# Both heads of a local attention unit weighed in one product, and every fourth unit normalised on GpSimd

**Profile.** The page is one execution under the profiler, slowest core; times in us unless marked ns, Lnnn a source line. Parts: engine busy times, 40 slices in busy tenths (PEclk is TensorE's granted clock), DMA queues, the critical chain, the costliest instruction groups (busy, mean ns, idle before and its releaser), DMA issues. The chain is left out here.

```text
span 1760.8 us, 29433 instructions; the slowest of 8 cores (1728.0 to 1760.8 us)
## 1 busy us (share of the span) xinstructions
PE 1593.2 (90%) x10896; PEld 981.2 (56%) x10896; DVE 1053.9 (60%) x2395; ACT 998.6 (57%) x2151; POOL 367.1 (21%) x352
## 2 busy tenths in 40 slices
PE   4879999999999987999999799999867699999988
PEld 1333444444444454656777577777657466666655
DVE  2645444445443466878899673555546667777735
ACT  3454434545554455878888653433346477777762
POOL 2000000000000004222222001212403355555562
PEclk9887889999999998999999899999978699999999
DMA  9743224232325457789666183534242300000001
GB/s 299 256 116 106 86 61 143 73 130 85 131 72 155 120 136 177 169 189 185 155 131 148 57 232 128 180 105 147 95 155 67 108 1 1 1 1 2 1 8 60
DMA packets 147566, 196.91 MB, mean 112 GB/s; under 512 B 64723, under 2 KB 104547, under 8 KB 141659
## 3 DMA queue, kind: packets, MB, share of 16 engines
q1 hardware_dynamic: 146848, 193.22, 39.1%
q0 software_dynamic: 576, 1.82, 0.4%
HBM read 145.97 MB, written 47.62 MB: 110 GB/s over the span
## 5 line engine op out<-in xcount | busy, mean ns | idle before, releaser
L866 DVE SCALAR_TENSOR_TENSOR pr_x_lo<-hT,mod_x_shift,pr_x_hi 128x512 f16<-128x512 f32 x224 | 169.6, 760 | 260.7 <-ACT pr_x_hi L727 260.1
L727 ACT ACTIVATE pr_x_hi<-hT,mod_x_shift 128x512 f16<-128x512 f32 x224 | 162.1, 733 | 225.2 <-PE pr_ps L645 221.6
L645 PE MATMUL pr_ps<-pr_x_hi,pr_w_hi 128*128 128x512 f16 x672 | 268.3, 399 | 11.4 <-DVE pr_x_lo L866 10.3
L645 PE MATMUL pr_ps<-pr_x_lo,pr_w_hi 128*128 128x512 f16 x672 | 268.0, 399 | 0.0
L645 PE MATMUL pr_ps<-pr_x_hi,pr_w_lo 128*128 128x512 f16 x672 | 267.8, 399 | 0.0
L2367 POOL TENSOR_TENSOR ml_p_lo<-ml_p_f,ml_p_hi 128x592 f16<-128x592 f32 x128 | 167.3, 1308 | 146.1 <-ACT ml_p_f L2333 146.1
L1184 DVE CUSTOM_DVE_ANT_0 lc_biased<-lc_score,lc_table,score_scale 128x385 f32<-128x385 f32 (+3 forms) x248 | 142.0, 573 | 43.7 <-PE lc_score L1101 22.0
L2410 DVE TENSOR_REDUCE ml_peaks<-ml_aux 128x1 f32<-128x512 f32 (+1 forms) x192 | 126.3, 684 | 46.5 <-PE ml_aux L2247 44.4
L1160 ACT ACTIVATE lc_probs<-lc_biased,lc_top 128x385 f32<-128x385 f32 (+3 forms) x256 | 148.2, 579 | 8.3 <-DVE lc_top L1184 6.6
L1154 ACT ACTIVATE lc_probsT<-lc_probsT_ps 128x384 f32<-128x384 f32 (+1 forms) x256 | 120.2, 469 | 45.8 <-PE lc_probsT_ps L1113 42.7
L1133 PE MATMUL lc_out<-lc_probsT,lc_v 128*64 128x64 f32 (+1 forms) x2880 | 141.1, 231 | 0.7 <-issue 0.6
(11 more groups left out here) (338 smaller groups left out, 3365.4 us busy)
## 6 DMA issues: line engine op xcount, KB each, us to landing
late_w<-in_ada_w SPq DMA_DIRECT2D x32, 512.0 KB, 4.0
pr_w_raw<-in_ev_w SPq DMA_DIRECT2D x6, 2048.0 KB, 8.1
lc_k<-na_k_dram SPq DMA_DIRECT2D x16, 512.0 KB, 12.8
lc_v<-na_v_dram SPq DMA_DIRECT2D x64, 128.0 KB, 5.7
o_raw<-mixT SPq DMA_DIRECT2D x32, 256.0 KB, 6.9
region<-in_xT SPq DMA_DIRECT2D x32, 256.0 KB, 5.7
x1T<-x_own SPq DMA_DIRECT2D x32, 256.0 KB, 3.5
mixT<-lc_mixed SPq DMA_DIRECT2D x7, 1024.0 KB, 4.8
```

Source lines behind the costliest of these rows:

```text
L645: last = nc.tensor.matmul(ps[e % BANKS][:, 0:width(n, f)], lhsT, rhs, start=(k == 0 and i == 0), stop=(k == KT - 1 and i == 2))
L727: nc.scalar.activation(hi, src, ACT.Identity, bias=mod.x_shift[:, k]).then_inc(hi_done, 1)
L866: nc.vector.scalar_tensor_tensor(lo, src, mod.x_shift[:, k], hi, ALU.add, ALU.subtract).then_inc(lo_done, 1)
```

**Old kernel.**

- time, median of 3 runs: 1762.65 us
- the profiled execution's own time: 1762.56 us
- its span, slowest core: 1760.8 us
- spans of the 8 cores: 1728.0 to 1760.8 us
- TensorE busy: 1593.2 us, 90% of the span
- VectorE busy: 1053.9 us, 60%
- ScalarE busy: 998.6 us, 57%
- GpSimd busy: 367.1 us, 21%

**Computes.**

```python
def neighbourhood_attention(q, k, v, rpb):          # 8 heads of 64; keys: 8 grid rows x 16 columns
    s = jnp.einsum('brqhd,brkwhd->bhrqkw', qg, kg).astype(jnp.float32) + bias[None]
    p = jax.nn.softmax(s.reshape(b, NA_HEADS, rows, GRID_W, kh * GRID_W), axis=-1)
    o = jnp.einsum('bhrqkw,brkwhd->brqhd', p, vg)
...
def window_gqa(q, k, v, sink, t5_bias):             # 8 query heads, 2 key heads; |i-j| <= 128
    s = jnp.where(jnp.asarray(valid)[None, :, None, None], s + bias[None, None], NEG)
    p = jax.nn.softmax(jnp.concatenate([s, sink_b], axis=-1), axis=-1)[..., :-1].astype(v.dtype)
    o = jnp.einsum('bnhgqk,bnkhd->bnqhgd', p, vb)
...
def even_layer(h, w_in, w_out, rpb, sink, t5_bias):
    o = jnp.concatenate([oa, ob], axis=-1) * jax.nn.silu(gate)
    return o @ w_out
...
def trunk(x, c, ...):
    h = rms_norm(x, norm_g[i]) * (1 + scale) + shift
    out = even_layer(...)   # layer 0; layer 1 is odd_layer: latent attention over all keys
    x = x + gate * out
    return rms_norm(x, final_g)
```

**Modification.** The weighing product of a key block takes the values of both heads (128 columns of weights) and the transposed weights of both heads (128 columns) at once. A unit's result takes 128 columns of PSUM in place of 64; of its four quarters two are used: head 0's values with head 0's weights in the upper rows, head 1's with head 1's in the lower. VectorE multiplies the gate in once per head, 64 rows at a time. GpSimd normalises every unit whose number leaves 1 when divided by 4, and does the table pieces of the next pair, two or three at a time, after these normalisations.

```diff
+    by_pool = lambda i: i % 4 == 1
+    pool_to = lambda i: (i + 3) // 4
+    FIRST_PIECE_AT = 1
...
-    mixed_to = [g + 1 for g in range(UNITS[-1].group + 1)]
+    mixed_to = [2 * (g + 1) for g in range(UNITS[-1].group + 1)]
...
+            def scale_bias(pair, i):
                 pp = pair % PB
-                pool.wait_ge(bias_in[pp], so_far(BIAS, pair) + (MASKS if pp == 0 else 0))
-                if pair == 4:
-                    pool.wait_ge(masks_in, 16 * 2)
-
-                scale = m.table_scale[:, int(pair >= 4):int(pair >= 4) + 1]
-
-                for bias in ([] if pair == 0 else [raw[pp][:, i, o] for i, o in PARTS] if pair < 4 else
-                             [raw_w[pp][:, e] for e in range(2)] + [sink[pp][:]]):
-                    nc.gpsimd.tensor_scalar(bias, bias, scale, None, ALU.mult).then_inc(bias_scaled, 1)
-                if pair:
+                if i == 0:
+                    pool.wait_ge(bias_in[pp], so_far(BIAS, pair) + (MASKS if pp == 0 else 0))
+                bias = raw[pp][:, PARTS[i][0], PARTS[i][1]] if pair < 4 else sink[pp][:] if i == 2 else raw_w[pp][:, i]
+                nc.gpsimd.tensor_scalar(bias, bias, m.table_scale[:, int(pair >= 4):int(pair >= 4) + 1], None, ALU.mult).then_inc(bias_scaled, 1)
...
+            def add_mask(pair, i):
...
+            def normalise(i):
+                at = probs[:, i % (TL + 1), KEY0:KEY0 + UNITS[i].keys]
+                pool.wait_ge(recip_done, i + 1)
+                nc.gpsimd.tensor_scalar(at, at, rtotal[:, i:i + 1], None, ALU.mult).then_inc(pool_made, 1)
+
+            pool.wait_ge(bias_in[0], so_far(BIAS, 0) + MASKS)
+            for i in range(2 * len(PARTS)):
+                add_mask(0, i)
+            for i in range(U):
+                if not by_pool(i):
+                    continue
+                normalise(i)
+                pair, place = UNITS[i].pair + 1, (i - first_of[UNITS[i].pair]) // 4 - FIRST_PIECE_AT
+                if place < 0 or pair == PAIRS:
+                    continue
+                scalings, pieces = (len(PARTS), 3 * len(PARTS)) if pair < 4 else (3, 9)
+                places = NB - FIRST_PIECE_AT
+                for piece in range(-(-place * pieces // places), -(-(place + 1) * pieces // places)):
+                    if piece < scalings:
+                        scale_bias(pair, piece)
+                    else:
+                        add_mask(pair, piece - scalings)
...
-                pe.wait_ge(probs_done, i + 1)
+                if by_pool(i):
+                    pe.wait_ge(pool_made, 1 + pool_to(i))
+                else:
+                    pe.wait_ge(probs_done, i + 1 - pool_to(i))
...
-                    for h in range(2):
-                        rows = slice(h * HD, (h + 1) * HD)
-                        last = nc.tensor.matmul(out_ps[u.group % 2][rows, u.slot * HD:(u.slot + 1) * HD], values[0:n, rows],
-                                                probsT[0:n, i % 2, j * P + h * HD:j * P + (h + 1) * HD], start=(j == 0), stop=(j == u.nk - 1))
+                    last = nc.tensor.matmul(out_ps[u.group % 2][:, u.slot * P:(u.slot + 1) * P], values[0:n],
+                                            probsT[0:n, i % 2, j * P:(j + 1) * P], start=(j == 0), stop=(j == u.nk - 1))
...
             def normalise(i):
+                if by_pool(i):
+                    return
...
-                cols, picked = slice(u.at * BAND, (u.at + 1) * BAND), src[:, 0:BAND]
-                view = lambda x: x[:, cols]
-                if not u.window:
-                    view = lambda x: x[:, cols].rearrange("p (r b c) -> p r b c", r=4, b=4)
-                    picked = picked.rearrange("p (b r c) -> p r b c", b=4, r=4)
-                nc.vector.tensor_tensor(view(mixed[pp]), picked, view(gT[pp]), ALU.mult).then_inc(mixed_done, 1)
+                cols = slice(u.at * BAND, (u.at + 1) * BAND)
+                for h in range(2):
+                    rows = slice(h * HD, (h + 1) * HD)
+                    picked = src[rows].rearrange("p (b h x) -> p h b x", h=2, x=HD)[:, h]
+                    if u.window:
+                        view = lambda x: x[rows, cols].rearrange("p (b x) -> p b x", x=HD)
+                    else:
+                        view = lambda x: x[rows, cols].rearrange("p (r b c) -> p r b c", r=4, b=4)
+                        picked = picked.rearrange("p b (r c) -> p r b c", r=4)
+                    nc.vector.tensor_tensor(view(mixed[pp]), picked, view(gT[pp]), ALU.mult).then_inc(mixed_done, 1)
```

More of the change, by code:

```diff
@@ L970, in local_stage @@
         bias_in = [m.bias_in, sem("bias_in1")]
-        zeroed, cleared, bias_scaled, table_done = sem("zeroed"), sem("cleared"), sem("bias_scaled"), sem("table")
+        pool_made, cleared, bias_scaled, table_done = sem("pool_made"), sem("cleared"), sem("bias_scaled"), sem("table")
         scores_done, biased_done, exp_done = sem("scores"), sem("biased"), sem("exp")
@@ L1043, in _ @@
         def _(pool):
[L1044 to L1047, removed]
+            nc.gpsimd.memset(zero[:], 0.0).then_inc(pool_made, 1)
+            pool.wait_ge(pool_made, 1)
+            def scale_bias(pair, i):
                 pp = pair % PB
-                pool.wait_ge(bias_in[pp], so_far(BIAS, pair) + (MASKS if pp == 0 else 0))
-                if pair == 4:
-                    pool.wait_ge(masks_in, 16 * 2)
-                scale = m.table_scale[:, int(pair >= 4):int(pair >= 4) + 1]
-                for bias in ([] if pair == 0 else [raw[pp][:, i, o] for i, o in PARTS] if pair < 4 else
-                             [raw_w[pp][:, e] for e in range(2)] + [sink[pp][:]]):
-                    nc.gpsimd.tensor_scalar(bias, bias, scale, None, ALU.mult).then_inc(bias_scaled, 1)
-                if pair:
+                if i == 0:
+                    pool.wait_ge(bias_in[pp], so_far(BIAS, pair) + (MASKS if pp == 0 else 0))
+                bias = raw[pp][:, PARTS[i][0], PARTS[i][1]] if pair < 4 else sink[pp][:] if i == 2 else raw_w[pp][:, i]
+                nc.gpsimd.tensor_scalar(bias, bias, m.table_scale[:, int(pair >= 4):int(pair >= 4) + 1], None, ALU.mult).then_inc(bias_scaled, 1)
@@ L1059, in _ @@
+            def add_mask(pair, i):
+                pp = pair % PB
+                if pair and i == 0:
                     pool.wait_ge(bias_scaled, len(PARTS) * min(pair, 3) + 3 * max(pair - 3, 0))
+                before = 12 * pair + i * (1 if pair < 4 else 2)
+                if before:
+                    pool.wait_ge(table_done, before)
                 if pair < 4:
[L1061 to L1066, removed]
-                else:
[L1068 to L1076, removed]
@@ new lines, in add_mask @@
+                    table, mask = ((edge, mask_edge), (inner, mask_inner))[i // len(PARTS)]
+                    part, o = PARTS[i % len(PARTS)]
+                    nc.gpsimd.tensor_tensor(table[pp][:, part, o], mask[:, part, o], raw[pp][:, part, o], ALU.add).then_inc(table_done, 1)
+                else:
+                    if pair == 4 and i == 0:
+                        pool.wait_ge(masks_in, 16 * 2)
+                    e = i // 3
+                    table, mask, c = ((full, mask_window, 0), (head, mask_window, P), (second, mask_second, 0))[i % 3]
+                    nc.gpsimd.tensor_tensor(table[pp][:, e, KEY0:W - c], mask[:, e, c:3 * P], raw_w[pp][:, e, c:3 * P],
+                                            ALU.add).then_inc(table_done, 1)
+                    pool.wait_ge(table_done, before + 1)
+                    nc.gpsimd.tensor_tensor(table[pp][:, e, KEY0 - 1:KEY0], zero[:], sink[pp][:], ALU.add).then_inc(table_done, 1)
```

**Forecast.** TensorE was taken to set the pace in local attention: at most +0.31 us a unit (some 75 us over 256 units), nearly half returned, so about +40 us, the rest nearly cancelling; forecast 1800 us, range 1770 to 1830.

**After the run.** Slower: a run takes 3.8% more time than it did.

| | before | after |
|---|---|---|
| time, median of 10 runs each | 1766.12 us | 1838.74 us |
| ratio, 95% interval | | 1.0383 [1.0319, 1.0447] |
| the profiled execution's span, slowest core | 1760.8 us | 1817.9 us |
| TensorE busy | 1593.2 us | 1636.5 us |
| VectorE busy | 1053.9 us | 1063.1 us |

A forecast was written before the change was run, and what follows sets the result against it.

The forecast's parts named there:

- The main cause, foreseen: Weighing product in local attention: one 128-column product gives up the heads' side-by-side running in the array's halves; about +40 us.
- that term: Weighing product on TensorE: longer stream less savings, +0.16 us a unit, about +40 us.
- the transposition's spacing of 0.13 us: 128-column fp32 transposes start 0.13 us apart; taken as the most that wide weighing records need, at most +0.31 us a unit.
- nearly half of it given back: TensorE: fewer weight loads, fewer shape switches and waiting moments return nearly half of +0.31 us, leaving +0.16 a unit.
- The way to the other side: TensorE's gaps are 64/128-wide switches that vanish and pay for the longer stream; near 1755 us; within 2% 0.32, faster 0.08.
- the rest nearly cancels: Local attention, VectorE and GpSimd: normalisations lost against gate reads gained, GpSimd has idle time; no term in the sum.
- a transposition held back for a microsecond by a table piece: GpSimd: a table piece ahead of a normalisation may delay a TensorE transposition by a microsecond; not added to the sum.
- Loses 64 normalisations and gains 64 gate reads: VectorE: loses 64 of 256 normalisations, gains 64 gate reads of 0.41 us, with fewer elements each; nearly cancels.

**Why the prediction was right in its direction and too low in its size.**

The prediction was 1800 us, 40 above the kernel before, in a range of 1770 to 1830. The measured ratio is 1.0383 [1.0319, 1.0447], some 68 us more. The median of the ten executions, 1838.74 us, lies above the range; the shorter five, 1822.25 to 1827.32 us, lie just inside it.

**The main cause, foreseen.** The kernel is slower above all because the two heads' weighing products, each 64 wide, ran side by side on the two halves of TensorE's array, and one product of 128 columns does not. With the wide product alone (and its gate reads) the kernel took 1.0236 [1.0196, 1.0275] of the time before, about +41 us, and the stage grew by 39.3 us of the 55.2 that the whole change costs. That it is the side-by-side running was shown in the kernel before, by taking the key blocks of one head first and then those of the other: the same records at the same mean length (232 and 233 ns) kept TensorE busy for 163.8 us in place of 129.8 (the weighing of full key blocks), and the kernel lost 1.7% with nothing else changed. The Trainium skill, TensorEngine Tiling (Array Packing), section Key Properties, says that different tiles can execute weight loads and products in parallel; the trace agrees: in the kernel before, the 64-wide records of the two heads start 0.007 us apart and the next two 0.058 us later, so that a half of the array takes one every 0.058 us while the other half does the same. A 128-wide record follows the one before it after 0.11 us, about twice that.

**The size of that term.** The step was: at most +0.31 us a unit by the transposition's spacing of 0.13 us, nearly half of it given back by fewer loads and switches, so +0.16 us a unit and about +40 us. The sum came out near: with the wide product and its gate reads the stage grew by 39.3 us, with one gate read per group by 34.8. That is in part luck. The wide records start 0.11 us apart, not 0.13, and the last of a unit starts 0.56 us after the first where it was 0.35 before, so the stretch is +0.21 us; and the half given back was worked out from no row. The average also hides two cases. In the neighbourhood pairs a unit grew by 0.29 us (1.28 to 1.57), and nothing came back. In the window pairs it grew by 0.07 us with the wide product alone (1.26 to 1.33), since there every product is now 128 wide.

**The way to the other side.** It said that the gaps between TensorE's steps are switches of width that vanish and pay for the longer stream. In a window unit that is so in part: the steps from the last transposition to the weighing and from the last weighing to the score fall from 0.20 to 0.11 us and from 0.15 to 0.11, which pays for some 0.13 of the 0.21 us. In a neighbourhood unit the scores stay 64 wide, and the change of width only moves: the first of these steps falls from 0.20 to 0.11 us, the second grows from 0.05 to 0.20.

**The step that failed: "the rest nearly cancels".** This said that GpSimd and VectorE together cost next to nothing. Of the 55.2 us by which the stage grew, 15.9 came with GpSimd's part and 4.5 with the second gate reads of VectorE. For GpSimd the prediction allowed a transposition held back for a microsecond by a table piece, and put no term in the sum. In the changed kernel TensorE idles 14.1 us ahead of transpositions that GpSimd ends, in seven places, up to 3.5 us in one. The cause is one that the prediction did not look at: not the length of a table piece but the load behind it. GpSimd takes up the next pair's first pieces (three in a neighbourhood pair, two in a window pair) after the sixth unit of a pair, when the load of that pair's bias has only just been issued (it takes 5.3 to 9.8 us to land), and waits for it 30.0 us in all while the next normalisation stands behind that wait. With the pieces started four units later this wait fell to 1.0 us, that of TensorE to 1.4 us, and the stage from 368.1 to 356.4 us. The 11.7 us include what follows a stop: TensorE's granted clock was 0.50 for about 5 us behind the longest, of 3.46 us. With GpSimd's part alone, the products left as they were, the kernel lost 1.7% [1.5, 1.9]; beside the wide product it is worth 15.9 us of the stage.

**VectorE.** "Loses 64 normalisations and gains 64 gate reads" was right in count: its busy time over the span went from 1053.9 to 1063.1 us. But the gate reads are not free. One over half the rows takes as long as one over all of them (418 and 415 ns on average), and without the second one of each group the stage with the wide product was 4.5 us shorter. Handing the normalisations to GpSimd gave nothing back on balance, since with the pieces late the stage was still 4.2 us longer than with VectorE doing them all (356.4 and 352.1).

**What stays open.** The timed ratio stands for some 68 us, the two profiled spans for 57.1 us; the interval of the ratio holds both, and no run says whether anything outside the stage has a share. Nor is it shown what the 4.2 us are that are left of GpSimd's part with the pieces late, or why GpSimd's part costs more without the wide product (26.7 us of stage) than beside it (15.9).

**What to carry to other kernels.**

Two products that use different halves of the array took much less than two products' time when they followed each other here: before such products are joined into one wide product, read from the trace how far apart their records start, and compare that with a wide record of the same type. When an engine is given both work on the critical path and preparations for later, look at what the preparations wait for, loads above all, since the critical work stands behind that wait in the same queue. And a stop of TensorE can cost more than its length: behind two of the stops the granted clock was 0.50 for some microseconds.

**What the runs showed of the hardware.**

The order of otherwise equal products was worth 1.7% of a whole kernel. With the two halves of the array in turn, a record started every 0.031 us on average, and with all key blocks of one half before those of the other every 0.045 us; in either order one half took a record every 0.058 us. A normalisation of 128x352 elements took 1.17 us on GpSimd and 0.43 us on VectorE, and with the table pieces late TensorE waited for it only 1.4 us in all. A stop of 3.46 us of TensorE was followed by about 5 us at 0.50 of the clock, in which a unit took 754.14 - 751.30 = 2.84 us in place of 1.57.
